# A two-block transformer step on one core: first loads and first additions reordered, one rotation moved from TensorE to VectorE

### What does this kernel compute?

```python
def first_block(x, ...):                  # a hybrid layer: attention and a state-space mixer
    h = rms_norm(x, g_mix)                # the first norm; g_mix is its gain
    ... = h @ w_in                        # xbc, dt, z, q, k, v, in that order in the kernel
    ...
def hybrid_layer(x, ...):                 # the second block
    h = jnp.einsum('btd,de->bte', x, w_in)
    xr, gr, q, k, v, qi, ki, wi, g_rnn, g_att = jnp.split(h, SPLIT_POINTS, axis=-1)
    ...
    qi = rope_partial(qi.reshape(B, T, IDX_HEADS, IDX_DIM), pos)      # 16 heads of 64, of which 16 are turned
    ki = rope_partial(ki.reshape(B, T, 1, IDX_DIM), pos)[:, :, 0, :]
    y_att = dsa_attention(q, k, v, qi, ki, wi, topk)                  # picks keys by qi and ki

def rope_partial(x, pos):
    ...
    out = jnp.concatenate([x1 * cos - x2 * sin, x2 * cos + x1 * sin, xf[..., rd:]], axis=-1)
```

### What does the change do?

The gain g_mix is stored in front of x in one tensor and is loaded with x's first tile, instead of by a load of its own ahead of the weights. The second granule is loaded, rounded and subtracted in two halves, as the first was. The additions of the first norm's squares are made by VectorE in slots 7 to 9, instead of by GpSimd from slot 2 on. In the indexer the multiplication with the constant rotation matrix is gone: VectorE's shuffle swaps rows 0 to 7 with 8 to 15 in every 32 partitions, and the sign is in the sine table. The key is copied out of PSUM first.

```diff
-    rs = norm_steps(P, 0, [1, 1, 2, 2, 3, 3, 4, 4])
+    for u in range(8):
+        P.put("norm_sq0", u, 1 + u // 2)
+        add = 7 + u // 3
+        if u:
+            P.put("norm_add0", u, add)
+            T.book(("norm", 0, u), 1 + u // 2, add, "norm_add0", u)
+    P.put("norm_add0", 8, add)
+    rs = P.chain(add + 1, 0, ("norm_sum", "norm_rs", "norm_spread", "norm_row"), (B, ("norm", 0), "norm_sum", "norm_row"))
+    T.book(("norm", 0, 0), 1, [t for t, x in P.due["norm_sum"].items() if 0 in x][0], "norm_sum", 1)
...
-        qi = P.chain(E("qi", u // 2) + 1 + u % 2, u, ("qi_copy", "qi_rot", "qi_rope"),
-                     (T, ("qi", u), "qi_rope", "qi_rope"), (B, ("qi", u), "qi_rot", "qi_rope"))
...
-            a, src = VL["g_mix"][0], weights(0)[0]
-            e.dma_start(cols[:, a:a + 16], A["cols"][:, a:a + 16]).then_inc(s["gain"], 16)
+            src = weights(0)[0]
             e.dma_start(raw[:, 0, 0:512], src[:, 0:512]).then_inc(s["raw0_first"], 16)
             e.dma_start(raw[:, 0, 512:1024], src[:, 512:1024]).then_inc(s["raw0"], 16)
-            for f in range(2, 16, 2):
-                e.dma_start(xT[:, f:f + 2, :], A["xT"][:, f:f + 2, :]).then_inc(s[f"x{f // 2}"], 16)
+            e.dma_start(xT[:, 2:4, :], x_in[:, 2:4, :]).then_inc(s["x1"], 16)
+            src = weights(1)[0]
+            e.dma_start(raw[:, 1, 0:512], src[:, 0:512]).then_inc(s["raw1_first"], 16)
+            e.dma_start(raw[:, 1, 512:1024], src[:, 512:1024]).then_inc(s["raw1"], 16)
+            for f in range(4, 16, 2):
+                e.dma_start(xT[:, f:f + 2, :], x_in[:, f:f + 2, :]).then_inc(s[f"x{f // 2}"], 16)
                 if f // 2 < RAW:
                     load(f // 2)
...
-                on.wait_ge(s["lo"], g + 1)
+                if g > 1:
+                    on.wait_ge(s["lo"], g + 1)
...
-                elif job == "w_gate2" and c == 0:
+                elif g == 1 or job == "w_gate2" and c == 0:
                     for i in range(2):
-                        on.wait_ge(*s("ln_lo", 2 * k + i + 1))
+                        if g == 1:
+                            on.wait_ge(*s("x_lo", i + 3))
+                            on.wait_ge(*second_done("lo", i))
+                        else:
+                            on.wait_ge(*s("ln_lo", 2 * k + i + 1))
                         for j in range(4):
...
-            def qi_rot(u):
-                on.wait_ge(*s("qi_copy", u + 1))
-                free_S(on, "qi", u)
-                mm(S("qi", u)[:, :], C("rot64"), pair(qi, u)).then_inc(s["qi_rot"], 1)
-
             def kw_pe(_):
                 kw, out, to = T("kw"), S("kw_dup"), S("kw_tr")
...
-                mm(out[:, 256:512], C("rotdup")[0:64, :], kw[0:64, 0:256])
...
+            def second_hi():
+                on.wait_ge(s["x1"], 16)
+                for i in range(2):
+                    gain_high(XH, 2 + i, xT, "g_mix", 2 + i).then_inc(s["x_hi"], 1)
+                    on.wait_ge(s["raw1" if i else "raw1_first"], 16)
+                    fn(second_half(slot(WH, 1), i), second_raw(i), ACT.Copy).then_inc(second_done("hi", i)[0], 1)
...
-            e.dma_start(xT[:, 0, :], A["xT"][:, 0, :]).then_inc(s["x0_first"], 16)
-            e.dma_start(xT[:, 1, :], A["xT"][:, 1, :]).then_inc(s["x0"], 16)
+            e.dma_start(xg[:, 0:272], A["xg"][:, 0:272]).then_inc(s["x0_first"], 16)
+            e.dma_start(xT[:, 1, :], x_in[:, 1, :]).then_inc(s["x0"], 16)
             on.wait_ge(s["zero"], 1)
             fn(stat[:, 0:1], small[:, 0:1], ACT.Copy)
-            on.wait_ge(s["gain"], 16)
             first_hi()
-            for f in range(2, 8, 2):
+            second_hi()
+            for f in range(4, 8, 2):
                 x_hi(f)
                 high(f // 2)
             for t in range(P.slots):
...
-                for n in range(5):
+                for n in range(1, 5):
...
+            def second_lo():
+                for i in range(2):
+                    on.wait_ge(s["x_hi"], i + 3)
+                    gain_low(XH, XL, 2 + i, xT, "g_mix", 2 + i).then_inc(s["x_lo"], 1)
+                    on.wait_ge(*second_done("hi", i))
+                    tt(second_half(slot(WL, 1), i), second_raw(i), f32(second_half(slot(WH, 1), i)),
+                       ALU.subtract).then_inc(second_done("lo", i)[0], 1)
...
+            def norm_add0(u):
+                acc = T("norm", 0, 0)
+                if u > 1:
+                    on.wait_ge(*s("norm_add0", u - 1))
+                if u == NORM_PAIRS[0]:
+                    m = tt(acc[:, 0:256], acc[:, 0:256], acc[:, 256:512], ALU.add)
+                else:
+                    on.wait_ge(*s("norm_sq0", u + 1))
+                    m = tt(acc[:, :], acc[:, :], T("norm", 0, u)[:, :], ALU.add)
+                m.then_inc(s["norm_add0"], 1)
...
+            def turned(out, x):
+
+                return e.stream_shuffle(out, x, SWAP)
...
             def qi_rope(u):
+                x, b = pair(qi, u), T("qi", u)
                 free_T(on, "qi", u)
                 on.wait_ge(s["tab"], 16)
-                on.wait_ge(*s("qi_rot", u + 1))
-                rotate(qi, u, T("qi", u), S("qi", u), tab[:, 2, :], tab[:, 3, :]).then_inc(s["qi_rope"], 1)
+                on.wait_ge(*s("qi_copy", u + 1))
+                turned(b[:, :], x).then_inc(*own.up())
+                on.wait_ge(*own.now)
+                rotate(qi, u, b, b, tab[:, 2, :], tab[:, 3, :]).then_inc(s["qi_rope"], 1)
 
             def kw_ki(_):
                 b, x = T("kw"), S("kw_dup")
                 on.wait_ge(s["tab"], 16)
                 on.wait_ge(*s("kw_pe", 1))
-                tt(b[:, 0:256], x[:, 256:512], tab[:, 3, :], ALU.mult)
-                tt(ki[:, :], x[:, 0:256], tab[:, 2, :], ALU.mult).then_inc(*own.up())
+                e.tensor_copy(b[:, 256:512], x[:, 0:256]).then_inc(*own.up())
+                on.wait_ge(*own.now)
+                turned(b[:, 0:256], b[:, 256:512]).then_inc(*own.up())
+                tt(ki[:, :], b[:, 256:512], tab[:, 2, :], ALU.mult).then_inc(*own.up())
+                on.wait_ge(*own.now)
+                tt(b[:, 0:256], b[:, 0:256], tab[:, 3, :], ALU.mult).then_inc(*own.up())
...
```

More of the change, by code:

```diff
@@ L33, in cst_layout @@
 def cst_layout():
-    names = [("ident", 128), ("tri", 128), ("ones", 128), ("tri2", 128), ("rot64", 128),
-             ("dup", 128), ("rotdup", 128),
+    names = [("ident", 128), ("tri", 128), ("ones", 128), ("tri2", 128), ("dup", 128),
              ("mult", 384), ("causal", 384), ("invf", 16)]
@@ L45, in col_layout @@
     names = [("conv_w", 64), ("conv_b", 16), ("lru_ba", 16), ("lru_bi", 16), ("ffn_wg", 132), ("ffn_bg", 44),
-             ("g_mix", 16), ("g_q", 16), ("g_k", 16), ("g_qrest", 1), ("g_krest", 1), ("g_attn_out", 8), ("d_skip", 8),
+             ("g_q", 16), ("g_k", 16), ("g_qrest", 1), ("g_krest", 1), ("g_attn_out", 8), ("d_skip", 8),
              ("g_ssm_out", 8), ("g_cross", 16), ("g_mem", 16), ("g_cq", 1), ("g_ck", 1), ("g_mlp", 16),
@@ L66 @@
     "add3": "dn", "ln_yw": "rq",
-    "ln_sub": "zero",
+    "ln_sub": "zero", "v2_copy": "v_copy", "kw_wi": "cv_copy", "tk_mask": "norm_add0",
     "hn_sq": "qk_sq", "lam_exp": "dt_exp", "lam_ln": "dt_ln", "xr_tap": "xbc_tap", "up_relu": "xbc_tanh",
@@ L119, in granules @@
     return out
+SWAP = [*range(8, 16), *range(8), *range(16, 32)]
 KIWI = ((0, 12), (12, 4))
@@ L127 @@
 ON_PE = {"norm_sum", "dt_rows", "dt_sums", "cb_pe", "xs_pe", "ssd_spread", "ssd_y", "ssm_sum",
-         "ssm_spread", "qk_tr", "sm_qk", "sm_tr", "sm_av", "hn_tr", "qi_rot",
+         "ssm_spread", "qk_tr", "sm_qk", "sm_tr", "sm_av", "hn_tr",
          "kw_pe", "ix_qk", "lru_pe", "ln_mean", "ln_mrow", "ln_s1", "ln_s2", "ln_rows"}
@@ L426, in make_plan @@
     for u in range(4):
-        qi = P.chain(E("qi", u // 2) + 1 + u % 2, u, ("qi_copy", "qi_rot", "qi_rope"),
-                     (T, ("qi", u), "qi_rope", "qi_rope"), (B, ("qi", u), "qi_rot", "qi_rope"))
+        qi = P.chain(E("qi", u // 2) + 1 + u % 2, u, ("qi_copy", "qi_rope"),
+                     (T, ("qi", u), "qi_rope", "qi_rope"))
     P.chain(E("kiwi") + 1, 0, ("kw_copy", "kw_pe", "kw_wi", "kw_ki"), (T, ("kw",), "kw_copy", "kw_ki"),
@@ L574, in program @@
         least = sb("least", [128, 6])
-        xT = sb("xT", [128, 16, 256])
+        xg = sb("xg", [128, 16 + 4096])
+        xT = xg[:, 16:].rearrange("p (f t) -> p f t", f=16)
+        x_in = A["xg"][:, 16:].rearrange("p (f t) -> p f t", f=16)
         raw = sb("raw", [128, RAW, GRAN])
@@ L639, in V @@
         def V(name, i=0, n=1):
+            if name == "g_mix":
+                return xg[:, i:i + n]
             a, _ = VL[name]
@@ L737, in part_done, with second_half, second_raw, second_done @@
             return (s[step], 1) if n == 4 else (s[step + "_first"], n)
+        def second_half(x, i):
+            return bass.AP(x.tensor, x.offset + 128 * i, [x.ap[0], [STEP, 4], [1, 128]])
+        def second_raw(i):
```

(28 more changed lines are left out.)

### What did one profiled run look like?

How to read it: one execution, slowest core, us unless ns; L and a number is a source line. 1 busy time by engine, 2 the same in 40 slices (tenths; PEclk the granted TensorE clock), 3 DMA queues, 4 the chain that set the end, 5 groups by cost and what they waited for, 6 DMA issues and landing times.

```text
span 2641.6 us, 51342 instructions
## 1 busy us (share of the span) xinstructions
PE 2620.4 (99%) x21782; PEld 2551.5 (97%) x21782; DVE 1752.3 (66%) x2536; ACT 1338.4 (51%) x1819; POOL 111.4 (4%) x76
## 2 busy tenths in 40 slices
PE   9999999999999999999999999999999999999998
PEld 9987898999999999999899999999999999999997
DVE  7787788765555555566786786556766656665666
ACT  6474675644443443444445774444555435543553
POOL 2000021100000000000000000000300000000003
PEclk9999999999999999999999999999999999999998
DMA  7544545565555555555454455555465555555553
GB/s 255 181 145 167 187 158 200 167 201 196 193 192 195 196 192 193 196 194 178 161 168 151 168 192 194 195 194 181 149 206 193 195 195 192 194 196 193 193 192 103
DMA packets 137173, 488.25 MB, mean 185 GB/s; under 512 B 15472, under 2 KB 18288, under 8 KB 136944
## 3 DMA queue, kind: packets, MB, share of 16 engines
q1 hardware_dynamic: 136656, 484.71, 54.6%
q10 hardware_dynamic: 288, 0.26, 0.0%
HBM read 482.82 MB, written 2.10 MB: 184 GB/s over the span
## 4 chain that ended last, share of the span: by engine, by line
PE 94%; DVE 4%; ACT 1%; issue 0%; DMA 0%; SPq 0%; POOL 0%; ACTq 0%; DVEq 0%
PE ps L839 93%; DVE WL L1890 1%; PE ps L842 1%; DVE XL L1898 1%; DVE xT L1890 1%; DMA raw<-in_w_in 0%; ACT WH L1308 0%; DVE T L1890 0%; DVE XL L1890 0%; ACT xT L1308 0%; DVE T L1898 0%; DVE small L1898 0%; ACT P L1308 0%; DVE AL L1898 0%; SPq L792 0%
## 5 line engine op out<-in xcount | busy, mean ns | idle before, releaser
L1890 DVE TENSOR_TENSOR WL<-raw,WH 128x1024 fp32r<-128x1024 f32 (+1 forms) x910 | 1123.8, 1239 | 769.7 <-ACT WH L1308 769.5
L1308 ACT ACTIVATE WH<-raw 128x1024 fp32r<-128x1024 f32 (+1 forms) x910 | 961.8, 1058 | 1245.8 <-PE ps L839 1242.3
L839 PE MATMUL ps<-XH,WH 128*128 128x256 f32 (+1 forms) x4704 | 1309.7, 278 | 5.8 <-DVE WL L1890 3.7
L839 PE MATMUL ps<-XL,WH 128*128 128x256 f32 (+1 forms) x4704 | 1301.0, 277 | 0.0
L839 PE MATMUL ps<-XH,WL 128*128 128x256 f32 (+1 forms) x4704 | 1300.9, 277 | 0.0
L839 PEld LDWEIGHTS ps<-XH,WH 128*128 128x128 f32 (+1 forms) x4704 | 882.7, 188 | 11.4 <-issue 10.3
L839 PEld LDWEIGHTS ps<-XL,WH 128*128 128x128 f32 (+1 forms) x4704 | 882.7, 188 | 1.8 <-issue 1.0
L839 PEld LDWEIGHTS ps<-XH,WL 128*128 128x128 f32 (+1 forms) x4704 | 882.6, 188 | 0.3
L839 PE MATMUL ps<-AH,WH 128*128 128x256 f32 x1792 | 495.2, 276 | 0.6 <-DVE AL L1890 0.4
L839 PE MATMUL ps<-AL,WH 128*128 128x256 f32 x1792 | 494.6, 276 | 0.0
L839 PE MATMUL ps<-AH,WL 128*128 128x256 f32 x1792 | 494.6, 276 | 0.0
(11 more groups left out here) (230 smaller groups left out, 1674.6 us busy)
## 6 DMA issues: line engine op xcount, KB each, us to landing
raw<-in_w_up SPq DMA_DIRECT2D x304, 512.0 KB, 4.3
raw<-in_w_in SPq DMA_DIRECT2D x223, 512.0 KB, 3.4
raw<-in_w_down SPq DMA_DIRECT2D x216, 512.0 KB, 4.0
raw<-in_w_out SPq DMA_DIRECT2D x64, 512.0 KB, 3.4
raw<-in_w_gates SPq DMA_DIRECT2D x64, 512.0 KB, 4.2
raw<-in_w_ckv SPq DMA_DIRECT2D x16, 512.0 KB, 3.3
raw<-in_w_cq SPq DMA_DIRECT2D x8, 512.0 KB, 4.1
raw<-in_w_co SPq DMA_DIRECT2D x8, 512.0 KB, 3.2
```

The source lines that it names most:

```text
L839: return e.matmul(out, l, r, start=start, stop=True, skip_group_check=True)
L1308: return e.activation(out, x, func, **kw)
L1890: return e.tensor_tensor(out, a, b, op)
```

### How long did it take before?

| | before |
|---|---|
| median of 3 runs | 2642.35 us (2642.11 to 2643.94) |
| the profiled execution's own time, its span | 2643.42 us, 2641.6 us |
| TensorE busy | 2620.4 us, 99%, 21782 matmuls |
| VectorE busy | 1752.3 us, 66% |
| ScalarE busy | 1338.4 us, 51% |
| GpSimd busy | 111.4 us, 4%, 76 instructions |
| VectorE's subtraction for the low part (L1890, 128x1024) | 910 times, mean 1239 ns |
| ScalarE's rounding for the high part (L1308, 128x1024) | 910 times, mean 1058 ns |
| GpSimd's additions (L1841, 128x512) | 50 times, mean 1534 ns |
| DMA | 488.25 MB, mean 185 GB/s |

### What happened to the run time?

Change in run time: -0.25%.

The changed kernel takes 2637.12 us (median of 14 runs, 2635.83 to 2638.73), the kernel before beside it 2643.86 us (14 runs, 2641.93 to 2646.08). The ratio is 0.9975, with a 95% interval of 0.9968 to 0.9982: 6.7 us less by the medians, 4.8 to 8.5 us by the interval.

A forecast was written before the change was run, and what follows sets the result against it. TensorE was taken to bound the kernel, busy 2620.4 of 2641.6 us. Additions 3.0, first loads 0.4 and rotation 3.9 sum to 7.3 us less, so 2635.0 us, with a range of 2631.5 to 2638.5.

The forecast's parts named there:

- third term: First loads: the weights' first half issued one DMA issue sooner, so the first real matmul starts earlier; 0.4 us.
- first term: First norm's additions, moved from GpSimd to VectorE: TensorE's 1.88 us wait and the low clock behind it go; 3.0 us.
- feared rival: Three additions beside one VectorE subtraction, 3.3 us against TensorE's 2.7: TensorE waits twice, 2645 us; chance of slower 0.03.
- The rotation: Indexer: rotation moved from TensorE to VectorE's shuffles saves 0.87 us four times and half for the key; 3.9 us.
- The halved second granule: Second granule's load at the start, in halves: adds nothing, since its weights were ready in time.

### Why was the prediction right, and where it missed?

**The measured gain has two causes, and the larger share of the prediction stands.** Forecast were 7.3 us less and 2635.0 us; measured were 6.7 us less, 2637.12 us against 2643.86, ratio 0.9975 (0.9968 to 0.9982). By the traces, the end of GpSimd's additions beside VectorE's subtractions gives 3.3 to 3.5 us, and the rotation moved off TensorE 3.4 us. Alone the first took the kernel from 2643.95 to 2641.25 us, the second to 2640.16 us. The third term, 0.4 us for earlier first loads, failed. That the sum came so near is partly luck: the first term was a little too small, the other two were too large.

**GpSimd's additions made VectorE late, and TensorE waited for it: right.** The forecast was 3.0 us. Beside seven additions of GpSimd in 13.35 us VectorE's subtraction took 2.13 us instead of 1.22, TensorE waited 1.88 us at 26 us, and its granted clock was 0.77 in the 6 us around. With the additions alone on VectorE the subtraction took 1.22 us, the wait was gone, and TensorE was 3.3 us ahead when ScalarE rounded granule 12 (the thirteenth block of 512 KB of weights); the time fell by 2.7 us (ratio 0.9990, 0.9981 to 0.9999). With all but 2 of 512 columns of GpSimd's additions left out, nobody doing them, it fell by 2.6 us. The two agree, so the cost was the slowing of VectorE in one stretch where it had no lead, and the additions on VectorE, 0.69 us for a whole tile, where it is two granules ahead, are free as far as the runs can tell, as was forecast. The term came out small because it counted lost matmuls only up to 30 us: from 30 to 38 us the kernel before did 69, the one with the additions moved 73. The feared rival was that three additions beside a subtraction would be too much for VectorE. Twice three additions did share a slot with a subtraction (2.14 and 1.87 us beside 1.22 us), but TensorE never waited there.

The Trainium skill, "SBUF — State Buffer", section "SBUF: two separate sides", says that VectorE with two operands in SBUF and GpSimd take turns at a shared pair of ports, one fully blocking the other. By that rule both engines would be slowed while they overlap; the trace agrees for VectorE, 2.13 us against 1.22, and for GpSimd, whose additions took 15.72 / 8 = 1.97 us in one run, against a mean of 1.53 us for all of them in the profile before.

**Was it the engine, or only the moment? Both.** With the additions kept on GpSimd but held back to 25.66 us the wait at 26 us vanished too, and TensorE was 2.15 us ahead. But they took 15.72 us, TensorE waited 1.85 us for the sum at 41.54 us with a clock of 0.81 around it, and the kernel took 2645.95 us (ratio 1.0006, 0.9997 to 1.0015). VectorE does the same eight in 1.41 + 2.14 + 1.87 = 5.42 us, and TensorE does not wait for the sum.

**The rotation: the mechanism was right, the term was too large.** Forecast were four times 0.87 us and half of it for the key, 3.9 us; measured were 3.4 us, both in the full change and alone, by ScalarE's roundings of weights ahead of and behind it (42.64 us apart instead of 46.04). The time of the kernel with the rotation alone moved, 3.8 us less (ratio 0.9983, 0.9974 to 0.9992), is too coarse to tell 3.4 from 3.9 us. The difference is one new wait: the next matmuls write accumulators that ScalarE still copies qi from, and TensorE's turns used to leave time for that copy. Without them TensorE comes sooner and waits for ScalarE (0.3 us in the list of waits; the next matmul starts 0.57 us after the last one instead of 0.11). The roundings move ahead by 0.35 us at this place, where the other three turns gain 0.8 to 0.9 us each and the key 0.44 us. The shuffles, 0.74 us each, made TensorE wait nowhere. The error was to price the removed instructions and not ask what else ends at that moment.

**The first loads: the step failed.** It was forecast that the weights' first half, issued one DMA issue earlier, would start the first real matmul 0.4 us sooner. That half was issued sooner, but x's first tile, issued by ScalarE's queue at the same moment, now shared the DMA engines with it: 3.8 us to land instead of 2.3. ScalarE takes x first and the weights after it, and so began at 4.54 us instead of 3.13; the first real matmul came at 6.13 us instead of 5.83. With an 8 KB load put in front of the weights again the same tile landed in 2.5 us and the matmul started at 5.82 us, which points to the weights' transfer beside it and to neither the tile's size nor its longer rows. The loads alone took the kernel to 2643.19 us from 2643.95 (ratio 0.9997, 0.9989 to 1.0006), no measurable difference. The forecast had taken the weights as the last to come and had not asked what the earlier issue collides with.

The Trainium skill, "DMA: Bandwidth & Descriptors", section "Queues, rings and completion order", says that each DMA engine goes round-robin between the queues that have work for it. By that rule two transfers of two queues, issued together, delay each other; the trace agrees, with 3.8 us for the tile when the weights were issued at the same moment and 2.5 us when they were issued 0.4 us later.

**The halved second granule: forecast to add nothing, and no run shows that it adds anything.** In the profiled execution of the kernel before, TensorE's first 20 matmuls were 0.21 us apart, twice the later 0.11 us, so the second granule was ready in time. In others TensorE is at its upper level when real work begins. With the additions alone moved it then waited 1.71 us at 10.60 us for the whole second granule; in the full change, with halves, the second granule came without such a wait and 0.60 us was waited at 12.73 us for the third. The full change is 4.04 us ahead of before, the additions alone 3.30 us. These 0.7 us could come from the halves where the clock is up early, but two executions that start with the same code also differ by 0.72 us at this point, and an execution with halves and a late clock was 3.42 us ahead. So whether the halves help stays open.

### What carries over to other kernels?

An engine with much idle time can still cost the bottleneck its time: look at what the durations of its neighbour do while it works, and move its work to where the neighbour has a lead. If it then ends too late, as it did here on GpSimd, let the neighbour do it there itself, provided that it is quicker at it. Before you issue a load earlier, look which other load is needed first and shares the engines. And when work is taken off the bottleneck, ask what that work was covering: here a copy of ScalarE took back 0.5 us of 3.9.

### What did the runs show of the hardware?

The moment at which TensorE goes from 1.2 to 2.4 GHz at the start differs by 3 to 5 us between executions that begin alike. Eight warm-up matmuls run from 1.10 to 4.88 us (to 4.60 and 4.67 us in two) in every kernel. After them four of the eight profiled executions had their matmuls 0.21 us apart until 9 or 10 us: the kernel before, the rotation alone, the loads alone, and the full change with a small load in front. In the other four they were 0.11 to 0.12 us apart almost from the first real one on: the kernel after (6.13 us), the additions alone (5.83 us), the additions held back on GpSimd and those left out. Old and new first loads are found on both sides, so the loads do not decide it. The early rise gives little back, since then the supply of granules holds TensorE up (1.71 us of waiting at 10.60 us).

The Trainium skill, "TensorE: Matmul & The Clock Gate", section "Part 1: The HAM clock gate", says that the gate's observation runs freely and does not start anew with the kernel, so that the transition moves from run to run, by 0.5 us either way. The traces agree that it moves, with matmuls 0.21 us apart until about 10 us in some executions and 0.11 us apart from 6 us on in others. That is far more than 0.5 us, and for this kernel the measurement counts.

Short waits were followed by the lower clock in some executions and not in others. Behind a wait of 1.88 us at 26 us the granted clock was 0.77 over the stretch, behind waits of 2.09 and 2.11 us at the same place 0.72 and 0.79, behind 1.85 us at 41.54 us 0.81, and behind 1.92 us at 10.59 us 0.83. Behind waits of 1.71 us at 10.60 us and 1.81 us at 10.84 us it stayed at 1.00. The wait of 1.88 us cost 3.4 us in all: the full change with a small load in front, whose execution ran like that of the kernel before up to there and did not wait, was 3.42 us ahead afterwards.
